# Moving one gate block of the merge from the last DeltaNet head into the join

### Which function is being tuned?

```python
h = rmsnorm(x, p['g_pre']) * (1.0 + scale) + shift
proj = h @ p['w_in']
ya, s_fin = gdn_branch(pa, ...)            # 4 heads, two directions, chunks of 64
yb = hyena_branch(pb, ...)
yc = merge_heads(oc) * jax.nn.silu(...)    # neighbourhood attention
yd = merge_heads(...) * jax.nn.silu(...)   # differential attention
ys = jnp.stack([ya, yb, yc, yd], axis=2)
br = jnp.einsum('blkw,kwd->blkd', ys, p['w_branch'])
gates = jax.nn.sigmoid((h @ p['w_merge'] + p['b_merge'])).reshape(b, l, N_BRANCH, D_MODEL)
y = jnp.sum(gates * br, axis=2) @ p['w_out']
x = x + gate * RMSNorm_post(y)
```

### What was edited?

Gate block g4 goes behind the first branch block (positions 20 and 21 are exchanged), so the last head is filled with four gate blocks instead of five: 22 eighths in place of 30. Three eighths fewer come ahead of the first level product, four fewer behind the last scan step, and two scan steps have no eighth in their middle; the second scan step is followed by three instead of two. In the join, seven eighths of g4 cover the wait for the last head's output instead of five of g5, and g5 is projected whole afterwards. ScalarE's gates and the weight splits on both engines move with this.

```diff
--- before.py
+++ after.py
@@ -305,9 +305,9 @@
         SIDES = (slice(0, 64), slice(64, 128))
         HALVES = tuple((c, slice(0, 64)) for c in SIDES)
         QUARTERS = tuple((slice(32 * i, 32 * i + 32), slice(32 * (i % 2), 32 * (i % 2) + 32)) for i in range(4))
-        JOIN_ORDER = (0, 1, 3, 4, 6, 2, 7, 5, 9, 8, 10, 11)
-        JOIN_BRANCH = (21, 23, 25, 27)
-        JOIN_AHEAD = ((22,), (24,), (26,), (28, 29))
+        JOIN_ORDER = (0, 1, 3, 4, 2, 6, 7, 5, 9, 8, 10, 11)
+        JOIN_BRANCH = (20, 23, 25, 27)
+        JOIN_AHEAD = ((21, 22), (24,), (26,), (28, 29))
         A_pairs = tuple((d, QUARTERS[2 * i + d][0], QUARTERS[2 * i + 1 - d][0], QUARTERS[d][1], QUARTERS[1 - d][1])
                         for d in range(2) for i in range(2))
         BETA_SQ, BETA_RN, O_STAT, INV, SUMS = 40, 50, 60, 65, 70
@@ -1162,15 +1162,15 @@
                         A_last_d(h)
                         fill(h, 15, 18)
                     else:
-                        fill(h, 26, 34)
+                        fill(h, 26, 31)
                         A_level_q(h)
+                        fill(h, 31, 32)
+                        A_level_d(h)
+                        fill(h, 32, 34)
+                        A_mid_q(h)
                         fill(h, 34, 35)
-                        A_level_d(h)
+                        A_mid_d(h)
                         fill(h, 35, 37)
-                        A_mid_q(h)
-                        fill(h, 37, 38)
-                        A_mid_d(h)
-                        fill(h, 38, 40)
                         A_last_q(h)
                         out(17)
                         for i in (2, 3):
@@ -1179,7 +1179,7 @@
                         pe.wait_ge(A_qn.sem, A_qn.at(layer, 6 * h + 5))
                         hidden(0, 0)
                         A_last_d(h)
-                        fill(h, 40, 42)
+                        fill(h, 37, 39)
                     if h < HEADS - 1:
                         pe.wait_ge(A_fev.sem, A_fev.at(layer, FRONT * (h + 1) + 8))
                     pe.wait_ge(A_x.sem, A_x.at(layer, 5 * h + 5))
@@ -1260,7 +1260,7 @@
                     A_levels(h)
 
                     if h == HEADS - 1:
-                        slots = ((), 42, 43), (((), 43, 44), ((), 44, 45)), (((), 45, 46), ((), 46, 48)), (((), 48, 49), ((), 49, 51)), (((), 51, 52), ((), 52, 56))
+                        slots = ((), 39, 40), (((), 40, 41), ((), 41, 42)), (((), 42, 43), ((), 43, 46)), (((), 46, 46), ((), 46, 48)), (((), 48, 48), ((), 48, 48))
                     elif h == HEADS - 2:
                         slots = ((), 18, 18), (((), 18, 19), ((), 19, 20)), (((), 20, 21), ((), 21, 22)), (((8,), 22, 22), ((), 22, 24)), (((9,), 24, 25), ((), 25, 26))
                     else:
@@ -1326,7 +1326,7 @@
                 def join():
 
                     for j, n in enumerate(JOIN_BRANCH):
-                        p = HEADS * UNIT + (5, 6, 7, 8)[j]
+                        p = HEADS * UNIT + (4, 6, 7, 8)[j]
                         pe.wait_ge(hi_ready.sem, hi_ready.at(layer, n + 1))
                         pe.wait_ge(lo_ready.sem, lo_ready.at(layer, n + 1))
                         later = later_pair(layer, 0, j - 1) if j else None
@@ -1336,9 +1336,10 @@
                             pe.wait_ge(A_su.sem, A_su.at(layer, 5 * HEADS - 1))
                             product(n, y_hi, y_lo, HEADS, 0, M[:, 0:1024], range(HEADS - 1))
                             next_gate = project(layer, n + 1, p, n + 1, p, KT)
-                            next_gate(0)
+                            for e in range(4):
+                                next_gate(e)
                             A_out(HEADS - 1, M[:, 1024:2048])
-                            for e in range(1, 5):
+                            for e in range(4, 7):
                                 next_gate(e)
                             pe.wait_ge(A_y.sem, A_y.at(layer, HEADS))
                         for s in range(2):
@@ -1350,11 +1351,10 @@
                                            (HEADS - 1,) if j == 0 and s == 0 else None)
                             last.then_inc(*((br_mm.sem, br_mm.step) if s == 0 else (block_done.sem, block_done.step)))
                         for i, u in enumerate(JOIN_AHEAD[j]):
-                            if j:
+                            if j or i:
                                 project(layer, u, p + i, u, p + i)
                             else:
-                                for e in range(5, KT):
-                                    next_gate(e)
+                                next_gate(KT - 1)
                         later = later_pair(layer, 0, j)
                         if later is not None:
                             for x in range(2):
@@ -1920,7 +1920,7 @@
                 ab = lambda i: ab_s[:, 40 * i:40 * i + 40]
                 def join_gate(g):
 
-                    act.wait_ge(block_done.sem, block_done.at(layer, (17, 18, 19, 20, 21, 23, 25, 27)[g]))
+                    act.wait_ge(block_done.sem, block_done.at(layer, (17, 18, 19, 20, 22, 23, 25, 27)[g]))
                     if g >= 4:
                         act.wait_ge(merged_step.sem, merged_step.at(layer, g - 3))
                     elif g == 0:
@@ -1989,11 +1989,14 @@
                     if more:
                         A_exp(h + 1)
                         A_silu(h + 1)
+                    else:
+                        join_gate(0)
                     A_mid(h)
                     if more:
                         A_hi(4 * h + 8)
                     else:
                         join_gate(1)
+                        A_hi(19)
                     A_keys(h, kd, 3, 1)
                     A_last_x(h)
                     if more:
@@ -2031,28 +2034,24 @@
                             copy(vn_p, M[:, 512:768].rearrange("p (d c) -> p d c", d=2)).then_inc(A_vn.sem, A_vn.step)
                         if not more and n == 3:
                             join_gate(3)
-                            A_hi(21)
                         act.wait_ge(A_va.sem, A_va.at(layer, scan_count(h, n)))
                         copy(vn, M[:, 1024:1280].rearrange("p (d c) -> p d c", d=2)).then_inc(A_vn.sem, A_vn.step)
                         if not more and n == 0:
                             sine(layer, 0)
-                            A_hi(20)
                         if not more and n == 1:
                             join_gate(2)
+                            A_hi(20)
                     if more:
                         A_front(h + 1, 9)
                         A_recall(h + 1)
                     else:
-                        A_hi(22)
+                        A_hi(21)
                     if h < HEADS - 2:
                         A_take(h + 2, 1)
                         A_front(h + 2, 0)
                         A_hi(4 * h + 11)
                         A_front(h + 2, 1)
                         A_front(h + 2, 2)
-                    if h == HEADS - 2:
-                        join_gate(0)
-                        A_hi(19)
                     if more:
                         A_spread(h + 1)
                 A.drain()
@@ -2082,9 +2081,10 @@
                     if later is not None:
                         rows_out(KT + later, mod_rows_later)
 
+                A_hi(22)
+                sine(layer, 1)
                 join_gate(4)
                 A_hi(23)
-                sine(layer, 1)
                 join_gate(5)
                 A_hi(24)
                 join_rows(0)
@@ -2765,7 +2765,6 @@
                         A_lo(4 * h + 7)
                     else:
                         split_y(h - 2, A_y, False)
-                        A_lo(19)
                     update(h)
                     if more:
                         A_decays(h + 1)
@@ -2787,6 +2786,7 @@
                         A_convolve(h + 1, 2)
                     else:
                         argument_turns()
+                        A_lo(19)
                         argument_rest()
                     if h and h != HEADS - 2:
                         split_y(h - 1, A_y, False)
@@ -2816,14 +2816,13 @@
                         argument(1)
                         argument_turns()
                         A_step(h, 1)
+                        argument_rest()
                         A_lo(20)
-                        argument_rest()
                         A_step(h, 2)
-                        A_lo(21)
                         A_prompt(h)
                         A_step(h, 3)
+                        A_lo(21)
                 A_out_squares(HEADS - 1)
-                A_lo(22)
                 A_out_normed(HEADS - 1)
                 A_out(HEADS - 1, M[:, 1024:2048])
                 split_y(HEADS - 1, A_y, False)
@@ -2907,6 +2906,7 @@
                         mul(halves(merged[:, 2 * j + s, :]), halves(gates), banks(M, 1024 * s)).then_inc(merged_step.sem, merged_step.step)
 
                 joined(0)
+                A_lo(22)
                 A_lo(23)
                 A_lo(24)
```

### Where does the old version spend its time?

How to read it: one execution, slowest core, us unless ns; L and a number is a source line. 1 busy time by engine, 2 the same in 40 slices (tenths; PEclk the granted TensorE clock), 3 DMA queues, 4 the chain that set the end, 5 groups by cost and what they waited for, 6 DMA issues and landing times.

```text
span 2373.7 us, 49195 instructions
## 1 busy us (share of the span) xinstructions
PE 2318.0 (98%) x19040; PEld 2223.2 (94%) x19040; DVE 1333.1 (56%) x2545; ACT 1020.1 (43%) x2194; POOL 284.1 (12%) x414
## 2 busy tenths in 40 slices
PE   6999999999999999999999999999999999999998
PEld 5999999999999999989989999999999999999898
DVE  5678846775334435663566787377742433366543
ACT  4877523332244325541367764333322542344322
POOL 1222120000111001200012222100000110111000
PEclk9999999999999999999999999999999999999999
DMA  7111241112434222214211112411132432222212
GB/s 269 52 46 48 70 157 49 46 46 81 127 87 96 94 95 88 77 51 148 90 72 57 52 46 73 150 44 46 45 92 74 92 89 80 76 74 63 100 63 89
DMA packets 63262, 195.43 MB, mean 82 GB/s; under 512 B 16376, under 2 KB 16542, under 8 KB 62928
## 3 DMA queue, kind: packets, MB, share of 16 engines
q1 hardware_dynamic: 46880, 148.55, 18.4%
q0 software_dynamic: 16176, 44.07, 7.2%
HBM read 177.97 MB, written 8.39 MB: 79 GB/s over the span
## 4 chain that ended last, share of the span: by engine, by line
PE 82%; DVEq 6%; DVE 5%; issue 3%; ACT 2%; DMA 1%; POOL 1%; POOLq 1%; SPq 0%; ACTq 0%
PE proj L819 51%; PE mix L819 27%; DVEq L2406 6%; PE mix L822 3%; DVE area L2395 1%; DVE w_lo L2395 1%; POOLq L653 1%; POOL area L602 1%; DMA merged<-in_w_mod 1%; ACT w_hi L1702 0%; DMA area<-raw 0%; DVE raw L2395 0%; DVE h_lo L2395 0%; ACT area L1702 0%; ACT merged L2338 0%
## 5 line engine op out<-in xcount | busy, mean ns | idle before, releaser
L819 PE MATMUL proj<-h_hi,w_hi 128*128 128x320 f32 x3072 | 735.2, 320 | 7.2 <-issue 4.2
L819 PE MATMUL proj<-h_lo,w_hi 128*128 128x320 f32 x3072 | 701.4, 309 | 0.0
L819 PE MATMUL proj<-h_hi,w_lo 128*128 128x320 f32 x3072 | 698.4, 309 | 0.0
L2395 DVE TENSOR_TENSOR w_lo<-raw,w_hi 128x1024 fp32r<-128x1024 f32 x232 | 289.4, 1248 | 450.9 <-ACT w_hi L1702 450.0
L819 PEld LDWEIGHTS proj<-h_hi,w_hi 128*128 128x128 f32 x3072 | 503.9, 188 | 19.3 <-issue 9.1
L819 PEld LDWEIGHTS proj<-h_lo,w_hi 128*128 128x128 f32 x3072 | 514.1, 188 | 0.0
L819 PEld LDWEIGHTS proj<-h_hi,w_lo 128*128 128x128 f32 x3072 | 512.7, 188 | 0.0
L1702 ACT ACTIVATE w_hi<-raw 128x1024 fp32r<-128x1024 f32 x232 | 246.1, 1061 | 535.1 <-PE proj L819 357.3
L819 PE MATMUL mix<-area 128*128 128x128 f32 (+8 forms) x4544 | 378.9, 257 | 9.0 <-DVE area L2619 5.2
L819 PEld LDWEIGHTS mix<-area 128*128 128x128 f32 (+5 forms) x4544 | 321.7, 154 | 49.1 <-issue 21.8
L1702 ACT ACTIVATE area<-mix 128x256 f32<-128x256 f32 (+7 forms) x386 | 154.8, 421 | 470.4 <-PE mix L819 365.7
(11 more groups left out here) (328 smaller groups left out, 2666.9 us busy)
## 6 DMA issues: line engine op xcount, KB each, us to landing
raw<-in_w_in SPq DMA_DIRECT2D x128, 512.0 KB, 3.5
raw<-in_w_mb SPq DMA_DIRECT2D x96, 512.0 KB, 3.5
raw<-in_w_mod POOLq DMA_DIRECT2D x32, 512.0 KB, 4.5
area<-in_bias POOLq DMA_DIRECT2D x64, 128.0 KB, 4.9
raw<-in_w_out SPq DMA_DIRECT2D x16, 512.0 KB, 3.5
out_x<-area SPq DMA_DIRECT2D x10, 512.0 KB, 2.6
merged<-in_w_mod SPq DMA_DIRECT2D x8, 512.0 KB, 11.2
area<-area POOLq DMA_DIRECT2D x64, 64.0 KB, 2.0
```

Of the source, the lines that this page charges most:

```text
L819: return T.matmul(out, l, r, start=start, stop=stop)
L2395: return V.tensor_tensor(out, a_, b_, op)
```

### How long did it take before?

| | |
|---|---|
| median of 3 runs | 2375.28 us (2373.08 to 2376.36) |
| profiled execution, its own time | 2375.28 us |
| its span in the trace | 2373.7 us |
| TensorE (PE) busy | 2318.0 us, 98% |
| weight loads (PEld) busy | 2223.2 us, 94% |
| VectorE (DVE) busy | 1333.1 us, 56% |
| ScalarE (ACT) busy | 1020.1 us, 43% |
| GpSimd (POOL) busy | 284.1 us, 12% |
| granted TensorE clock | 0.998 of full speed |

### What happened to the run time?

New time over old: 1.0058, so slower.

The changed kernel took 2388.94 us (median of 4 runs, 2388.62 to 2392.16) against 2375.82 us before: a ratio of 1.0058, 95% interval 1.0044 to 1.0073. The forecast was 2382.3 us, at most 2386.5. The profiled execution's span is 2386.9 us, 13.2 us above the one before.

A forecast was written before the change was run, and what follows sets the result against it. The prediction took TensorE to bound the stretch from the last head through the join. Its terms, 1.5 + 1.8 + 0.5 - 0.3 = 3.5 us per layer, 7 us for two, gave 2382.3 us, range 2377.5 to 2386.5.

The forecast's parts named there:

- TensorE bounds the stretch: From the last recurrence head through the join TensorE waits for almost nothing; the change can only move waits, not save much.
- The first level product (40 small matmuls) waits for VectorE's spread of the inverses: Last head: starts 1.1 us earlier for 2.6 us of work not done; net loss about 1.5 us per layer.
- The weights of block 22: Join, after the branch product: one eighth (0.88 us) covers ScalarE's rounding and VectorE's remainder; stall about 1.8 us per layer.
- The tail: Around the last output: a weight split loses its shadow, another precedes the squares, two waits lose cover; 0.5 us per layer.
- two fewer switches between products: On TensorE, switching between products two times fewer gives back about 0.3 us per layer.

### Why the prediction had the direction right and the size wrong

The main cause: eight eighths of a projection (an eighth is six matmuls, 0.88 us), 7.04 us of TensorE work per layer, were taken out of the last head, whose length is set by a chain over all engines, and were done later on. From the first eighth ahead of the last head to the second part of the first branch product, which needs that head's output, the kernel took 58.55 and 58.63 us before (layers 0 and 1), and 58.46 and 58.17 us with six of those eighths gone from it: next to no time came back. To the end of the gate blocks that follow, by when both kernels have done the same work, it then took 7.2 and 6.8 us longer, 14.1 us in all (from the same first eighth, 65.5 and 65.6 us before, 72.7 and 72.4 us after), of which 13.1 us show in the whole time. Two more kernels with these six eighths gone, 5.3 us of work, put the length of the chain at 57.0 us (18 spare matmuls in the first wait) and 57.2 and 57.9 us (the three eighths back ahead of the first level product and taken from the scan steps instead), so 0.7 to 1.6 us of the 5.3 could be had.

With that gate block left out of the kernel before altogether, 14.1 us of work less, the time was 2377.34 us against 2376.09 us: TensorE looks 98% busy, but in that arrangement taking the block's work away won nothing. That kernel had the head's start of the change, too, with the first level product three eighths earlier; this start alone, with all the work kept, cost 6.4 us (2381.53 against 2375.18 us), so the run by itself does not say what the block would give with the start of before.

Point by point:

- *TensorE bounds the stretch and waits for almost nothing, so little can be saved.* No gain was to be had, as said. But this first sentence is also where the forecast went wrong. That TensorE never waited did not show by how much it was the longer one. With spare matmuls keeping its clock up, the chain took 57.0 us, so the lead was about 1.5 us per layer, under two eighths. I priced each wait from the two rows at its ends, and did not ask how much shorter than the work the whole chain was.
- *The first level product (40 small matmuls) waits for VectorE's spread of the inverses: a net loss of 1.5 us per layer.* The wait came, 2.95 and 2.63 us. The loss measured more, about 3.4 and 3.0 us up to the end of the second level product, for a term that was missing from the sum: behind the wait the granted clock was 0.50, which is 1.2 GHz of 2.4, and the matmuls there took 1.5 us longer in each layer. The Trainium skill, page "TensorE: Matmul & The Clock Gate", section "What's actually happening", describes a gate that lets TensorE's array run at one of two speeds according to how busy it has lately been; the trace agrees with its two levels (1.00 and 0.50 of 2.4 GHz in the windows). With 18 spare matmuls in the gap the clock stayed at 1.00, the stretch became 1.4 and 1.2 us shorter, and the time fell from 2388.94 to 2385.60 us. Without the clock the loss is 1.9 and 1.5 us, near the forecast.
- *The weights of block 22, the gate block behind the first branch product, come 1.8 us too late.* The size was right: 1.71 us in layer 0 and 1.7 us in layer 1, with rounding and remainder in series as said. But it is no loss of its own: with two eighths held back for it the wait went, 1.8 us came up ahead of the last head's split output, and the time was 2389.20 us. (In layer 0 of that run the clock fell behind the new wait and took another 1.5 us; in layer 1 it did not, and nothing was won there either.)
- *The tail costs 0.5 us, and two fewer switches between products give 0.3 back.* Mis-sized: the wait for the context tokens' state was 0.5 us, that for the normed output 0.9 us, per layer. I had set one moved weight split against one eighth of cover. Of the four eighths behind the last scan step, which used to cover the state's copy too, none was left, and that wait was not in my sum. No row shows the 0.3 by itself.

The sum was 3.5 us per layer. By rows of waits and clock it is 3.4 + 1.7 + 1.4 = 6.5 us in layer 0, where 7.2 us were lost. Of the remaining 0.7 us, 0.45 are in products that start behind a wait: the transposes of the last head's output took 0.77 us instead of 0.55, block 22's 48 matmuls 7.27 instead of the 7.04 of a gate block without a wait ahead of it. The chain gives nearly all of it from the other side: 7.04 us of work taken out of the head, and next to no time won there.

The same 22 eighths in the head took 2387.87 to 2389.20 us in three placements: with the three eighths back at the head's start, at the scan's cost, it was 2387.87 us, and a wait of 1.5 us for the state took the place of the wait for the spread. So with the eighths gone the place mostly says which wait is seen, and whether the clock falls behind it. With all 30 eighths in the head the place does count: there TensorE was the longer one, and the early start of the level products alone cost 6.4 us.

### What carries over to other kernels?

A filler under a chain of dependent steps is free only up to the point where both are equally long, and a saturated engine does not tell how far that point is. Before moving filler out, compare the two lengths; where the chain's own length is not known, all of the filler's time (here 7.04 us per layer, and 7.2 and 6.8 us lost) is a first estimate of what the move can cost. Leaving that filler out in a test run, with everything else kept in place, tells how much of it is on the path. A wait that can be shifted from one place to the next without changing the total is a sign that the chain, and not the place, is what binds.

### What did the runs show of the hardware?

TensorE's granted clock fell to half behind idle gaps as short as 2.6 us, and not each time: in the four kernels whose first level product waited for VectorE's spread, with gaps of 2.6 to 3.0 us, it fell behind six of the eight. Where it stayed up (2.6 us in layer 1 of the kernel with only the head's start changed, 2.8 us in layer 0 of the one without gate block 4) the level product took 1.38 us, as before. In both layers of the changed kernel the slow matmuls cost 1.5 us, about half the length of the wait itself on top of it.

Two shorter waits close together did the same. In the kernel with two eighths of the join held back, waits of 0.9 and 1.8 us with 1.6 us of work between them were followed by a clock of 0.50 in layer 0 and by 1.00 in layer 1. In the kernel without gate block 4, waits of 1.8 and 1.2 us with 1.1 us of work between them were followed by 0.50 in layer 0; in layer 1 the eighths behind them ran at 0.50 too.

GpSimd's power step on the same few numbers took 1.20 us in every other kernel here and 2.04 us in both layers of the kernel without gate block 4; no run here shows why.
